# Eight ScalarE activations per block in place of one GpSimd product for the masked decays of a state space stage

**Trace summary.** The page is one execution under the profiler, slowest core; times in us unless marked ns, Lnnn a source line. Parts: engine busy times, 40 slices in busy tenths (PEclk is TensorE's granted clock), DMA queues, the critical chain, the costliest instruction groups (busy, mean ns, idle before and its releaser), DMA issues.

```text
span 2588.4 us, 39112 instructions
## 1 busy us (share of the span) xinstructions
PE 2517.3 (97%) x17091; PEld 2283.8 (88%) x17091; DVE 1214.8 (47%) x1853; ACT 832.5 (32%) x1232; POOL 187.1 (7%) x158
## 2 busy tenths in 40 slices
PE   6989999999999999999999999999999999999998
PEld 5948867899998999999988687769999989999997
DVE  3587788423235312323367878873323352222325
ACT  5433223512226322121364332253222452212222
POOL 0031110001110000000001301100011100000000
PEclk9999999999999999999999999999999999999999
DMA  7332111133332232323214321013332312222221
GB/s 256 108 109 69 41 35 68 58 123 115 104 100 82 82 102 94 102 94 102 82 41 137 81 86 28 28 68 98 116 106 82 113 59 68 87 66 82 66 82 41
DMA packets 215200, 223.88 MB, mean 86 GB/s; under 512 B 29544, under 2 KB 205104, under 8 KB 214134
## 3 DMA queue, kind: packets, MB, share of 16 engines
q1 hardware_dynamic: 215030, 221.38, 27.3%
HBM read 212.71 MB, written 8.65 MB: 86 GB/s over the span
## 4 chain that ended last, share of the span: by engine, by line
PE 87%; DVE 6%; ACT 2%; DMA 1%; issue 1%; SPq 1%; POOL 0%; DVEq 0%; ACTq 0%
PE ps L668 65%; PE ps L651 4%; PE ps L639 3%; PE ps L1190 3%; PE ps L718 2%; DVE arena L1735 1%; PE ps L909 1%; PE ps L1367 1%; PE ps L1095 1%; DVE arena L1872 1%; PE ps L1169 1%; DMA weights<-in_w_in_dram 1%; PE ps L1145 1%; PE ps L1333 1%; PE ps L1332 1%
## 5 line engine op out<-in xcount | busy, mean ns | idle before, releaser
L668 PE MATMUL ps<-arena_parts,weights_parts 128*128 128x320 f32 x8768 | 1513.0, 310 | 1.5 <-DVE arena L1558 1.5
L668 PEld LDWEIGHTS ps<-arena_parts,weights_parts 128*128 128x128 f32 x8768 | 1339.5, 188 | 24.0 <-DVE modulation L1456 6.6
L548 DVE TENSOR_TENSOR weights_parts<-weights,weights_parts 128x2048 fp32r<-128x2048 f32 (+2 forms) x134 | 269.9, 2014 | 759.4 <-ACT weights_parts L540 759.3
L668 PE MATMUL ps<-normed_parts,weights_parts 128*128 128x320 f32 x2528 | 575.5, 309 | 0.0
L668 PEld LDWEIGHTS ps<-normed_parts,weights_parts 128*128 128x128 f32 x2528 | 424.6, 188 | 0.0
L540 ACT CAST weights_parts<-weights 128x2048 fp32r<-128x2048 f32 (+2 forms) x134 | 224.3, 1674 | 256.1 <-PE ps L668 146.4
L639 PE MATMUL ps<-arena_parts,weights_parts 128*128 128x320 f32 x768 | 123.2, 315 | 1.9 <-DVE arena_parts L1974 1.9
L639 PEld LDWEIGHTS ps<-arena_parts,weights_parts 128*128 128x128 f32 x768 | 114.7, 188 | 6.4 <-DVE arena_parts L1974 2.9
L1987 DVE TENSOR_TENSOR act<-arena,ps 128x640 f32<-128x640 f32 x40 | 32.9, 821 | 174.5 <-PE ps L668 174.5
L651 PE MATMUL ps<-arena_parts 128*128 128x320 f32 x448 | 95.5, 319 | 14.3 <-DVE arena_parts L803 10.1
L2346 ACT CAST arena_parts<-act 128x640 fp32r<-128x640 f32 x44 | 31.8, 727 | 238.0 <-DVE act L1987 236.7
(11 more groups left out here) (282 smaller groups left out, 2586.1 us busy)
## 6 DMA issues: line engine op xcount, KB each, us to landing
weights<-in_w_in_dram SPq DMA_DIRECT2D x48, 1024.0 KB, 5.4
weights<-in_ada_w_dram SPq DMA_DIRECT2D x40, 1024.0 KB, 6.4
weights<-in_ffn_w_gate_dram SPq DMA_DIRECT2D x22, 1024.0 KB, 5.4
weights<-in_ffn_w_up_dram SPq DMA_DIRECT2D x22, 1024.0 KB, 5.4
weights<-in_ffn_w_down_dram SPq DMA_DIRECT2D x24, 768.0 KB, 4.3
weights<-in_w_out_dram SPq DMA_DIRECT2D x8, 1024.0 KB, 5.0
residual_dram<-residual SPq DMA_DIRECT2D x2, 2560.0 KB, 12.1
residual<-residual_dram SPq DMA_DIRECT2D x2, 2560.0 KB, 9.3
```

The costliest lines, as they stand in the source:

```text
L548: Vc(dve.tensor_tensor(part_view(m, 1), raw_view(n), part_view(m, 0).bitcast(F32), ALU.subtract) .then_inc(vector_done, 1), "part", m)
L668: m = pe.matmul(tokens(s)[0:cols, lo:hi], a[:, k, oc], x[k][:, lo:hi], start=k == 0 and i == 0, stop=k == n - 1 and i == 2)
```

**Timings so far.**

| what | value |
|---|---|
| median of 3 runs | 2593.48 us (2593.43 to 2594.08) |
| profiled execution, its own time | 2590.26 us |
| its span | 2588.4 us |
| TensorE matmul busy | 2517.3 us (97%) |
| VectorE busy | 1214.8 us (47%) |
| ScalarE busy | 832.5 us (32%) |
| GpSimd busy | 187.1 us (7%) |
| of that, line 2405 (`dA_tri`), 20 products of 128x1024 | 43.3 us, 2172 ns each |

**Reference program.**

```python
def ssd(x, dt, a, bm, cm, h0):
    ...
    acum = jnp.cumsum(dt * a, axis=2)
    xdt = x * dt[..., None]
    ...
    diff = acum[:, :, :, None, :] - acum[:, :, None, :, :]
    lmat = jnp.exp(jnp.where(tri, diff, -jnp.inf))
    scores = jnp.einsum('bcihn,bcjhn->bcijh', cm, bm) * lmat
    y_diag = jnp.einsum('bcijh,bcjhp->bcihp', scores, xdt)
    ...
    y_off = jnp.einsum('bcihn,bchpn->bcihp', cm, h_starts) * jnp.exp(acum)[..., None]
    return (y_diag + y_off).reshape(b, L, H, P), h_final
```

**Patch.** GpSimd no longer writes `dA_tri`. ScalarE writes it head by head: an activation with the identity function copies the 128 x 128 triangle with one scale per partition, eight of them for a (c, r). The tiles of chunk 0 are written right after the exponentials called `decays`, ahead of `xskip`; the two tiles of chunk c+1 are written in ScalarE's program after all exponentials of chunk c. TensorE waits for ScalarE's count instead of GpSimd's.

```diff
@@ -1089,7 +1089,7 @@
                     Tn(m.then_inc(tensor_done, 1), "x_tok", c)
 
                 def decay_sums(c, r):
-                    pe.wait_ge(pool_done, Gp["dA_tri", c, r])
+                    pe.wait_ge(scalar_done, Sc["dA_tri", c, r])
                     s = take(pe, "S", "seg", c, r)
                     for half in range(2):
                         m = pe.matmul(slot(s)[:, 512 * half:512 * half + 512], K(("t_gt_j", "t_lt_j")[r]),
@@ -2107,6 +2107,17 @@
                 Sc(sc.activation(chunk_decay.rearrange("p c r h -> p r c h"),
                                  slot(s)[:, 512:552].rearrange("p (r c h) -> p r c h", r=2, c=NT), ACT.Exp)
                    .then_inc(scalar_done, 1), "decays")
+
+                def masked_decays(c, r):
+                    if c:
+                        sc.wait_ge(tensor_done, Tn["acc", c - 1, r] if c > 1 else Tn["seg", 0, r])
+                    for h in range(HEADS):
+                        Sc(sc.activation(dA_tri[:, r, P * h:P * h + P], K(("t_le_i", "t_ge_i")[r]), ACT.Identity,
+                                         scale=dA[:, c, 8 * r + h:8 * r + h + 1]).then_inc(scalar_done, 1), "dA_tri", c, r)
+
+                sc.wait_ge(scalar_done, Sc["hid", 2])
+                for r in range(2):
+                    masked_decays(0, r)
                 sc.wait_ge(tensor_done, Tn["x_tok", NT - 1])
                 sc.wait_ge(vector_done, Vc["dskip"])
                 for o in range(4):
@@ -2127,6 +2138,8 @@
                             sc.wait_ge(tensor_done, Tn["acc", c, r])
                             Sc(sc.activation(E_acc[c % 2][:, r, :], slot(used("acc", c, r))[:, 0:512], ACT.Exp)
                                .then_inc(scalar_done, 1), "acc", c, r)
+                        if c + 1 < NT:
+                            masked_decays(c + 1, r)
                 sc.wait_ge(tensor_done, Tn["y", NT - 2])
                 tile_hi(sc, l, "hy", 2)
                 tile_hi(sc, l, "hy", 3)
@@ -2393,17 +2406,6 @@
                 at_layer(l)
                 if l == 0:
                     pool.wait_ge(const_in, 16)
-                pool.wait_ge(vector_done, Vc["dA"])
-                pool.wait_ge(tensor_done, Tn["conv", "xbc", 5])
-                pool.wait_ge(scalar_done, Sc["hid", 2])
-                for c in range(NT):
-                    for r in range(2):
-                        if c >= 1:
-                            pool.wait_ge(tensor_done, Tn["acc", c - 1, r] if c > 1 else Tn["seg", 0, r])
-                        tri = K(("t_le_i", "t_ge_i")[r]).unsqueeze(1).broadcast_to([P, HEADS, P])
-                        d = dA[:, c, 8 * r:8 * r + 8].unsqueeze(2).broadcast_to([P, HEADS, P])
-                        Gp(pool.tensor_tensor(dA_tri[:, r, :].rearrange("p (h n) -> p h n", h=HEADS), tri, d, ALU.mult)
-                           .then_inc(pool_done, 1), "dA_tri", c, r)
                 add_squares(pool, "ssm", 4)
 
                 (cos_total, cos_rest), (sin_total, sin_rest) = K_sums["cos"], K_sums["sin"]
```

**Effect.** New time over old: 1.0034, so close to no change.

The change made the kernel slower: 2600.72 us (median of 6, 2599.30 to 2605.33) against 2593.35 us (median of 6, 2591.22 to 2594.08). The ratio is 1.0034, 95% interval 1.0021 to 1.0046.

A forecast was written before the change was run, and what follows sets the result against it. TensorE was taken as 97% busy, with VectorE and a modulation block's load also on the state space stage's chain. Plus about 2 and minus about 1 us per layer, about plus 2 for both, gave 2595.5 us, range 2590 to 2601.

The forecast's parts named there:

- VectorE gets time back: State space stage: VectorE regains about 2.8 us per layer in chunk 0, 3 in chunk 1; about 1 reaches TensorE, in chunk 1.
- An activation costs 0.2 to 0.29 us: ScalarE's 160 added small activations: 0.2 to 0.29 us each, 3.2 to 4.6 us per chunk, two chunks' worth before the first copy.
- The copy ends at 147.5 to 150 us: First copy of modulation rows, behind two chunks' activations on ScalarE: ends near 147.5 to 150 us, columns 1.5 to 4 us later.
- The next modulation block and its load move by 0.5 to 3 us: Behind the columns: next modulation block used 0.5 to 3 us later; the load behind it, 5.77 us on the chain, moves too.
- together plus about 2 us per layer: Added cost per layer in the stage: plus about 2 us, against minus about 1 us gained.
- The strongest way to a slower time: Activations at 0.35 us or more: first columns wait 6 us, later chunks stall too, about 2602 us; slower had chance 0.20.

**Why the prediction was wrong.**

The prediction said no change that matters, 2595.5 us (2590 to 2601). The kernel became slower, 2600.72 us for 2593.35 us.

**The main cause.** In chunk 0 of the state space stage ScalarE writes the two tiles of chunk 1 ahead of the first copy of modulation rows, and TensorE has nothing to do until that copy: it stood idle for 4.48 us in the first layer and 5.09 us in the second, where the kernel before had waited 2.21 us for VectorE. With only those two tiles per layer moved behind the first and third copy, and all 160 activations still on ScalarE, the kernel took 2588.52 us against 2593.73 us, ratio 0.9984 (0.9975 to 0.9993). With only those two tiles given to ScalarE and the other eight left on GpSimd, it took 2599.86 us, ratio 1.0027 (1.0017 to 1.0038). So the place of these tiles in ScalarE's program made the loss, and the amount of work did not.

Point by point:

- *VectorE gets time back, and about 1 us per layer of it reaches TensorE.* Right. Two 128x512 products fell from 4.22 us on the chain to 1.28 us without GpSimd beside them. The stretch of chunk 1 fell from 15.45 to 14.18 us in both layers, 1.27 us each; with GpSimd still writing the tiles of chunks 2 to 4 it stayed at 15.45 us. The Trainium skill ("SBUF — State Buffer", Who interferes with whom) states that a VectorE instruction with two SBUF inputs contends with a GpSimd instruction that reads SBUF; by that rule such a product should shrink once GpSimd is silent, and the trace agrees (1.94 us beside it, 0.67 us without).
- *An activation costs 0.2 to 0.29 us, two chunks of them 6.4 to 9.2 us.* A little low. Eight took 2.44 us, and the 32 ahead of the copy 9.68 us (4.79, 2.44 and 2.45).
- *The copy ends at 147.5 to 150 us, the columns are 1.5 to 4 us late.* Right, near the top. The copy ended at 151.71 us in a trace whose stage began 1.90 us later, so at 149.8 us by the old time. The stretch up to the columns grew by 3.74 and 3.55 us.
- *The next modulation block and its load move by 0.5 to 3 us; together plus about 2 us per layer.* This is the step that failed. The term measured 5.3 us (3.74 and 1.60) and 3.8 us (3.55 and 0.26). The prediction had set the columns 1.5 to 4 us late and then, without a reason, the whole term at about 2 us; the top of its range came in, 3.74 and 3.55 us, and the clock stands in no term. TensorE's granted clock behind the idle 4.48 us was 0.64 for 0.86 before, that is, more of the stretch at 1.2 GHz than at 2.4 GHz. In the first layer two row blocks behind the wait took 1.94 us instead of 1.07 us, where the kernel before had one; in the second layer both kernels had one (0.81 for 0.86). So the clock's extra loss lies in the first layer. The 1.31 us wait for the fourth block's load did vanish there, but the slow blocks took more than it gave. With TensorE kept busy on eight products of constants through the wait, the clock behind it was 1.00 in both layers and every block took 1.07 us. With five it was 0.87 and 1.00, and the blocks right behind the copy took 1.07 us. In these traces the half clock right behind the copy therefore followed from the idle time. The Trainium skill ("TensorE: Matmul & The Clock Gate", Part 1) says that the array's default state is throttled and that activity releases it; this trace agrees, by that 1.07 against 1.94 us.
- *The strongest way to a slower time: an activation of 0.35 us, a 6 us wait at the columns and stalls in the later chunks, 2602 us.* The time came near, in part by luck: the wait came with 4.48 and 5.09 us, but the activations cost 0.30 us and the later chunks did not stall (the 25.16 us that follow chunk 1's first part are the same before and after).

The sum as it came out, both stages: plus 7.3 us up to the columns, plus 1.9 us from there to the scores, minus 2.5 us in chunk 1, 6.6 us together; the medians differ by 7.4 us.

What stays open is the clock's share of the median. With five products in the wait (4.56 us, about the wait's length) the two stages stood 3.5 us above before instead of 6.6, but the time was 2598.59 us, ratio 1.0029 (1.0018 to 1.0040), which does not differ from the change's 1.0034. The mean granted clock of each run is on record: 0.984 to 0.987 for the change, 0.986 to 0.992 for 35 runs of the kernel before, and 0.987 to 0.992 with five products. There four of seven runs stood at 0.991 or 0.992 and took 2594.62 to 2598.59 us, and three at 0.987 to 0.989 took 2601.19 to 2604.51 us. The one of these three that was profiled (2601.19 us) had a clock of 0.67 at 30 to 45 us, ahead of the stage, so at least part of what it lost has nothing to do with the wait. The time outside the stage differs from one execution to the next, in part by stretches of a lower clock: 8.2 us of the 14.8 us between the two profiled spans lay outside the stage.

**What to carry to other kernels.**

Work that moves to an engine with idle time is priced by what stands behind it in that engine's program, not by the engine's busy share: here ScalarE was 34% busy, and a copy of 0.36 us behind 9.7 us of tiles held TensorE. With half of these tiles moved behind the copy, TensorE's wait fell to 0.42 us. List the engine's next outputs in the order in which others need them, and put the moved work into the gap behind the most urgent one; the same 160 activations were then a gain. When a range is forecast for a wait, a value from its lower half needs a reason; here the top came in, and in one layer the clock behind the wait added to it.

**What the runs showed of the hardware.**

- A ScalarE activation of 128x128 from SBUF with one scale per partition has a record of 394 ns, but eight in a row take 2.44 us. So they start about 292 ns apart (2.44 less 0.394, over 7), and the record overstates the price in a row by a third. Four of 128x640 take 2.98 us with records of 820 ns, so 720 ns apart. From the two distances comes an estimate of 0.83 ns per column and 0.19 us per instruction that does not depend on the columns.
- After 4.48 us of idle time the granted clock of TensorE was 0.64 over the next 14 us. Where eight unread products filled the same wait, it was 1.00, and with five 0.87. Shorter waits can be followed by the lower clock too, but not each time: behind about 1.7 us of waiting for a load a row block took 1.94 us in one trace and 1.07 us in another.
- One kernel's median hides several microseconds that change with each execution, and they go with its mean granted clock: in one series of 23 runs the kernel before took 2588.88 to 2590.86 us at 0.992, 2593.84 to 2595.27 us at 0.989 and 2597.80 us at 0.986.
